# A decoder layer with a mixture of experts: the last two down projections in smaller transfers, and the last expert's order changed

**Profile.** One profiled execution on the slowest core, in us unless ns is written; L12 is line 12 of the kernel. 1 busy time (PEld: TensorE's weight loads), 2 busy tenths in 40 slices (PEclk: granted clock), 3 DMA queues, 4 the chain that ended last, 5 costly groups with the idle time before them and its releaser, 6 DMA issues.

```text
span 1275.9 us, 15455 instructions
## 1 busy us (share of the span) xinstructions
PE 1183.7 (93%) x6205; PEld 626.1 (49%) x6205; DVE 394.6 (31%) x713; ACT 265.8 (21%) x414; POOL 7.5 (1%) x27
## 2 busy tenths in 40 slices
PE   7999999989999999999988889899999989999986
PEld 6998887888634344333333333334433333343422
DVE  5887666546311122111111111212111111121112
ACT  6555445445211111010110001101101010010102
POOL 1000000000000000000000000000000000000000
PEclk9999999999999999999999999989999999999998
DMA  9454323476789999999999999999999999999994
GB/s 314 170 199 140 125 92 122 167 281 260 305 359 428 428 428 428 428 429 429 428 427 429 428 429 428 429 427 427 428 430 429 427 429 425 393 428 430 429 427 182
DMA packets 55078, 454.28 MB, mean 356 GB/s; under 512 B 6332, under 2 KB 6500, under 8 KB 30468
## 3 DMA queue, kind: packets, MB, share of 16 engines
q1 hardware_dynamic: 54864, 453.74, 85.8%
q10 hardware_dynamic: 180, 0.07, 0.0%
HBM read 452.74 MB, written 1.05 MB: 356 GB/s over the span
## 4 chain that ended last, share of the span: by engine, by line
PE 56%; DMA 39%; DVE 2%; issue 1%; ACT 1%; DVEq 0%; SPq 0%; ACTq 0%
DMA ring<-in_moe_w_down 39%; PE ps L880 14%; PE ps L909 12%; PE ps L549 3%; PE ps L551 3%; PE ps L550 3%; PE ps L853 2%; PE ps L564 2%; PE ps L919 2%; PE ps L565 2%; PE ps L566 2%; PE ps L683 1%; PE ps L537 1%; PE ps L891 1%; PE ps L837 1%
## 5 line engine op out<-in xcount | busy, mean ns | idle before, releaser
L909 PE MATMUL ps<-ring,wring 128*64 128x512 f32 x1024 | 232.1, 600 | 53.7 <-DMA ring<-in_moe_w_down 52.3
L880 PE MATMUL ps<-ring,wring 128*64 128x512 f32 x1024 | 225.0, 597 | 0.0
L909 PEld LDWEIGHTS ps<-ring,wring 128*64 128x64 f32 x1024 | 70.4, 137 | 203.0 <-issue 124.1
L997 ACT ACTIVATE wring<-ps 128x512 f32<-128x512 f32 (+1 forms) x105 | 53.0, 521 | 532.3 <-PE ps L880 438.7
L1682 DVE COPY wring<-ps 128x512 f32<-128x512 f32 x32 | 22.1, 691 | 410.7 <-PE ps L880 410.7
L880 PEld LDWEIGHTS ps<-ring,wring 128*64 128x64 f32 x1024 | 72.4, 138 | 141.1 <-issue 141.0
L1690 DVE TENSOR_TENSOR wring<-ps,bguT 128x512 f32<-128x512 f32 x64 | 44.0, 687 | 309.1 <-PE ps L891 309.1
L880 PE MATMUL ps<-mid,wring 128*64 128x512 f32 x512 | 116.6, 609 | 3.6 <-DVE wring L1696 2.4
L997 ACT ACTIVATE ysb<-ps 128x512 f32<-128x512 f32 x36 | 21.5, 598 | 271.3 <-PE ps L909 265.7
L880 PEld LDWEIGHTS ps<-mid,wring 128*64 128x64 f32 x512 | 37.2, 140 | 72.7 <-issue 72.4
L853 PEld LDWEIGHTS ps<-wring 128*128 128x128 f32 x480 | 55.8, 191 | 23.5 <-issue 23.5
(11 more groups left out here) (306 smaller groups left out, 1389.0 us busy)
## 6 DMA issues: line engine op xcount, KB each, us to landing
ring<-in_moe_w_gate_up SPq DMA_DIRECT2D x64, 2048.0 KB, 22.9
ring<-in_moe_w_down SPq DMA_DIRECT2D x64, 2048.0 KB, 25.5
mid<-in_moe_w_gate_up SPq DMA_DIRECT2D x32, 2048.0 KB, 23.3
wring<-in_moe_w_gate_up SPq DMA_DIRECT2D x16, 2048.0 KB, 26.2
hs<-in_moe_w_gate_up SPq DMA_DIRECT2D x16, 2048.0 KB, 27.7
wring<-in_ssd_w_in SPq DMA_DIRECT2D x10, 2048.0 KB, 8.0
wring<-in_xa_w_kv SPq DMA_DIRECT2D x4, 2048.0 KB, 8.5
wring<-in_ssd_w_out SPq DMA_DIRECT2D x4, 2048.0 KB, 7.7
```

Of the source, the lines that this page charges most:

```text
L880: last = mm(ps[a][SLOTS * half:SLOTS * (half + 1), :], xs[:, m, c % 2, :], w[:, kk, c0:c0 + 512], start=s + kk == 0, stop=s + kk == GP)
L909: last = mm(ps[D_BANK][SLOTS * half:SLOTS * (half + 1), :], act[:, k, :], w[:, kk, 512 * half:512 * (half + 1)], start=k == 0, stop=k == K ...
L997: return nc.scalar.activation(out_, in_, func, **kw)
```

**Old kernel.**

- time, median of 3 runs: 1278.32 us (1276.92 to 1278.54)
- the profiled execution's own time: 1277.69 us
- its span in the profile: 1275.9 us
- TensorE matmul busy: 1183.7 us (93%)
- VectorE, ScalarE busy: 394.6 us (31%), 265.8 us (21%)
- moved by DMA: 454.28 MB, mean 356 GB/s
- chain that ended last: TensorE, DMA: 56%, 39%

**Computes.**

```python
def expert_block(args):
    xb, e = args
    gu = xb @ w_gate_up[e] + b_gate_up[e]
    gate = jnp.minimum(gu[..., :D_FF], SWIGLU_LIMIT)
    up = jnp.clip(gu[..., D_FF:], -SWIGLU_LIMIT, SWIGLU_LIMIT)
    act = (up + 1.0) * (gate * jax.nn.sigmoid(gate * SWIGLU_ALPHA))
    return act @ w_down[e] + b_down[e]
...
out = jnp.zeros((t, d), h.dtype).at[row_tok].add(ys * row_gate[:, None].astype(ys.dtype), mode='drop')
```

**Patch.** The four last transfers of 2 MB become eight of 1 MB, each with a semaphore of its own, and TensorE waits for each piece where it needs it. In the last pair of experts the scatter rows and the sums of expert 31 are turned right behind its gate-up, ahead of the down of expert 30. The turned scatter rows and the swiglu's result get places of their own (`scatT_end`, `act_end`). The down of expert 31 runs in two parts, with the scatter of expert 30 between them.

```diff
+        act_end = part(wring, 0, 512, r="p (k s) -> p k s", k=KD)
+        scatT_end = part(wring, 512, 768)
...
             for n in range(2 * DP):
                 sp.wait_ge(gu_used, GP * (NE - 2) + n + 1)
-                sp.dma_start(dn_last(n), dn_dram[NE - 2 + n // DP, n % DP, :, :, :]).then_inc(dl_ready[n], 16)
+                for kk in (0, 2):
+                    sp.dma_start(dn_last(n)[:, kk:kk + 2, :],
+                                 dn_dram[NE - 2 + n // DP, n % DP, :, kk:kk + 2, :]).then_inc(dl_ready[2 * n + kk // 2], 16)
...
                         n = DP * final + s
-                        pe.wait_ge(dl_ready[n], 16)
...
+                        if final is not None and kk % 2 == 0:
+                            pe.wait_ge(dl_ready[2 * n + kk // 2], 16)
...
-            regular(PAIRS - 1, 1, False, 0)
-            scatter_transpose(PAIRS - 1, 2)
-            down(PAIRS - 1, 1, 1)
-            scatter(PAIRS - 1, 1)
+            i = PAIRS - 1
+            scatter_transpose(i, 1)
+            pe.wait_ge(gate_b, 2 * i + 1)
+            pe.wait_ge(up_b, 2 * i + 1)
+            gate_up(i, 1)
+            pe.wait_ge(scat_ok, 2 * i + 2)
+            for t in range(TC):
+                last = tr(ps[G_BANK][:, P * t:P * (t + 1)], scat[:, t, :], ident)
+            last.then_inc(st_ps, 1)
+            transposes(i, 1)
+            down(i, 0, 0)
+            pe.wait_ge(y_ok, 2 * i + 1)
+            pe.wait_ge(act_ok, 2 * i + 2)
+            for s in range(DP):
+                w = dn_last(DP + s)
+                for kk in range(4):
+                    k = 4 * s + kk
+                    if kk % 2 == 0:
+                        pe.wait_ge(dl_ready[2 * (DP + s) + kk // 2], 16)
+                    for half in range(2):
+                        last = mm(ps[D_BANK][SLOTS * half:SLOTS * (half + 1), :], act_end[:, k, :],
+                                  w[:, kk, 512 * half:512 * (half + 1)], start=k == 0, stop=k == KD - 1)
+                last.then_inc(dn_used, 1)
+                if s == 0:
+                    scatter(i, 0)
+            pe.wait_ge(sT_ok, 2 * i + 2)
+            scatter(i, 1, scatT_end)
...
-            regular(PAIRS - 1, 1, False)
-            scatter_out(PAIRS - 1, 2)
-            down_out(PAIRS - 1, 1)
+            i = PAIRS - 1
+            scatter_out(i, 1)
+            gate_out(i, 1)
+            act_.wait_ge(st_ps, 2 * i + 2)
+            fn(scatT_end, ps[3][:, 0:SEQ], ACT.Copy).then_inc(sT_ok, 1)
+            sigmoid(i, 1)
+            down_out(i, 0)
+            down_out(i, 1)
...
-            regular(PAIRS - 1, 1, False)
+            i = PAIRS - 1
+            dve.wait_ge(st_ps, 2 * i + 1)
+            scatter_rows(NE - 1, NE - 1)
+            up_out(i, 1)
+            swiglu(i, 1, NE - 1, act_end)
```

More of the change, by code:

```diff
@@ L215, in build @@
         d_ready = [sem(f"d_ready{s}") for s in range(DP)]
-        dl_ready = [sem(f"dl_ready{s}") for s in range(2 * DP)]
+        dl_ready = [sem(f"dl_ready{s}") for s in range(4 * DP)]
         (par_ps, par_sb, std, normed, nt_ps, nt_dve, nt_act, dt_ps, dt_e, dt_s, da_ok, ac_ps,
@@ L911, in down, with scatter @@
                     last.then_inc(dn_used, 1)
-            def scatter(i, c):
+            def scatter(i, c, rows=scatT):
                 pe.wait_ge(y_ok, 2 * i + (c + 1))
@@ L918, in scatter @@
                         r = slice(SLOTS * half, SLOTS * (half + 1))
-                        mm(ps[4 + 2 * half + t][:, :], scatT[r, P * t:P * (t + 1)], ysb[r, :], start=False, stop=True,
+                        mm(ps[4 + 2 * half + t][:, :], rows[r, P * t:P * (t + 1)], ysb[r, :], start=False, stop=True,
                            skip_group_check=True)
@@ L1683, in up_out, with swiglu @@
                               ps[1][:, :].rearrange("p (q j) -> p j q", j=4)).then_inc(gus_dve, 1)
-            def swiglu(i, c, expert):
+            def swiglu(i, c, expert, dst=act):
                 b4 = bguT[:, ds(expert * 16, 16)].rearrange("p (a h j) -> p a j h", a=2, h=2)
@@ L1701, in swiglu @@
                 dve.wait_ge(sg_ok, 2 * i + (c + 1))
-                v.tensor_tensor(act[:, :, :].rearrange("p (h j) s -> p j h s", h=2), gu[:, 1, :, :, :],
+                v.tensor_tensor(dst[:, :, :].rearrange("p (h j) s -> p j h s", h=2), gu[:, 1, :, :, :],
                                 sg[:, :, :, :], ALU.mult).then_inc(act_ok, 1)
```

**Estimate beforehand.** Bound by the weight stream until 1240 us, then by TensorE's dependent chain; its terms summed to 2.6 us won, or 4.3 with the clock kept up, about even chances, giving 1275.0 us, range 1273.0 to 1276.9.

**Outcome.** Change in run time: -0.25%.

| | before | after |
|---|---|---|
| time, median of 20 runs | 1276.89 us (1272.52 to 1281.33) | 1273.84 us (1270.14 to 1275.73) |
| span of the profiled execution | 1275.9 us | 1273.6 us |
| end of the last gate-up to start of the last scatter (the tail) | 23.80 us | 20.71 us |

The ratio of the times is 0.9975, with a 95% interval of 0.9966 to 0.9984: about 3.2 us faster (2.0 to 4.3). Single runs of either kernel spread over 5 us and more, so the comparison of the two traces goes by the tail, which leaves out what differs ahead of it: in the six traces of this document the last gate-up ends anywhere from 1237.92 to 1240.81 us. The tail starts where the last gate-up matmul ends (its row's start and length added: 1236.43 + 3.65 = 1240.08 us before, 1237.16 + 3.65 = 1240.81 us after) and ends where the last scatter starts (1263.88 in the earlier trace rows, and 1261.52).

What follows compares the result with a forecast made beforehand.

Steps and rivals of the forecast that it cites:

- The time, 1275.0 us and "faster": Whole kernel: 1275.0 us, range 1273.0 to 1276.9; faster by over 0.2% (2.6 us) 0.66, within 0.2% 0.30, slower 0.04.
- two sums: Chain to the last scatter: 2.6 us won with the clock as it was, 4.3 if kept up; about even chances.
- the sum of 4.3: Same chain at full clock: first down ends at 1249.1, chain at 1259.6, 4.3 us won; about even chances.
- Turns into the gap, swiglu beside the down, one more wait for the result copy: Around expert 30's down: turns (1.09 and 0.44 us) and 1.32 us swiglu idle leave the chain; copy wait adds 0.70.
- The clock might stay up if the gap is filled: First down: filling the 2.60 us idle gap may keep the clock up, ending it at 1249.1 instead of 1250.8.
- "The last weights have landed by about 1255": End of the weight stream: landed before the last down begins at 1256.10, so data is no longer what it waits for.
- the third pair of pieces is there by 1250.1: Weights in the tail: estimated back from the end at 1255, with 1 MB taking 2.45 us at 430 GB/s.
- The way to be slower: a lower rate with 1 MB: Weight stream: 1 MB transfers lower its rate, last piece some 9 us later, about 1279 to 1281 us; slower 0.04.

**Why the prediction was right or wrong.**

The main cause: in the tail, from the end of the last gate-up to the start of the last scatter, the kernel waits for weights and for a chain of small steps in turn, and the change shortens both. The tail was 23.80 us before and is 20.71 us after. Starting each quarter of a down on its own 1 MB gave 1.89 us of it when it was done alone. Turning the last expert's sums and doing its swiglu behind its own gate-up gave 1.23 us alone. Both together gave 3.09. These shares are read from one trace each; in time neither part alone is clear of noise, at 0.9992 (0.9978 to 1.0006) and 0.9994 (0.9981 to 1.0007) of the kernel before, and only the whole change is, at 0.9975 (0.9966 to 0.9984). What remains in the changed kernel is bound by the arrival of weights up to 1253.25 us of the trace.

- **The time, 1275.0 us and "faster".** Measured were 1273.84 us and a ratio of 0.9975, about 3.2 us won. The 1275.0 was 3.3 us below 1278.32, the median of three runs; over 20 runs the kernel before took 1276.89, which accounts for the 1.2 us between the forecast time and the measured one. The 3.3 us lay between two sums, 2.6 us with a clock that falls in the first down and 4.3 with full clock. The clock stayed at full, and the tail shrank by 3.09: against the sum of 4.3, the first down took 0.49 us longer (7.58 against 7.09) and the first half of the second 0.65 longer (4.20 against 3.55), both with a wait for weights inside, and the other terms 0.07 together. That a value between the two cases came close is luck.
- **Turns into the gap, swiglu beside the down, one more wait for the result copy.** This held. Both turns end at 1242.76, 1.95 us behind the last gate-up, and the wait until the down's result is copied out of PSUM is 0.70 us as priced. But its worth was forecast without the weights: with this order alone, the transfers left at 2 MB, TensorE stood 1.35 and 1.34 us until two of them landed, and 1.23 us were won, not the 2.6 or more of the sums.
- **The clock might stay up if the gap is filled, and would then be worth 1.7 us (8.78 less 7.09 us for the first down).** It did stay up: the granted clock is 1.00 through the first down, where before it had fallen to 0.50 (1.2 of 2.4 GHz) from 1244 to 1247 after 2.60 us of idling. The size failed in the old kernel. With nothing but 14 transposes, whose result nobody reads, put into its gap the clock stayed at 1.00 and the tail shrank by 0.31 us, because TensorE, done sooner with the first 2 MB, waited 1.15 us for the second. What the clock is worth inside the changed kernel was not run; by estimate it is about 1.0 us, the 1.7 less the 0.27 and 0.40 us that its downs wait for weights anyway. The Trainium skill, "TensorE: Matmul & The Clock Gate", "Part 1: The HAM clock gate", says that a monitor of TensorE's activity sets its clock to one of two levels. The trace before agrees: from 1240 to 1258 its windows show 1.00 or 0.50, and 0.80 in the one in which the clock fell (1243 to 1244).
- **"The last weights have landed by about 1255", so that data is no longer what TensorE waits for, and the third pair of pieces is there by 1250.1.** This is the step that failed most. It was read from the bytes moved, which fall to 217 GB/s in 1254 to 1256 (344 in the first of the two microseconds, 90 in the second). The issue rows say that the last transfer landed at 1257.2 and the third at 1252.3; in the kernel after, the sixth piece came at 1253.25, 12.4 us behind the last gate-up where the forecast had 10.0. In the trace before, the weights' queue goes on in single packets behind the fall: its last of 16 KB starts at 1256.15 and its very last, of under 512 bytes, at 1256.8. The Trainium skill, "DMA: Bandwidth & Descriptors", says in "Queues, rings and completion order" that one copy is split over up to 16 engines, and in "Why a DMA increments its semaphore by 16 and not by 1" that only the full count means that all data has landed. The trace agrees in that the landing lies 2.2 us behind the start of the microsecond with 90 GB/s; which engine came last is not shown.
- **What the small transfers bring.** The forecast had no term for them beyond that the third pair "holds up neither case for long". Alone they brought 1.89 us of tail, the larger share. The first down starts 0.19 us behind gate-up instead of 2.60 us, and what is left of it behind the landing of its last piece takes 1.94 us. With 2 MB it took 4.1 us in the kernel before (1247.4 to 1251.46), and 3.65 where the 14 transposes kept the clock up; so the smaller pieces, and not the clock, make most of the difference.
- **The way to be slower: a lower rate with 1 MB.** It did not come. The last piece landed 17.3 us behind the last gate-up, against 17.1 with 2 MB.

The down in two parts, with a scatter between them, is not where the gain lies: with the scatter put ahead of the whole down the time was 0.9979 of the kernel before (0.9966 to 0.9992), against 0.9975 (0.9966 to 0.9984) for the change.

**What to carry to other kernels.**

At the end of a weight stream read the landing of each transfer from its issue row, not from the fall of the byte rate, and put every step of the new chain behind the landing that it needs before adding up. If the last transfers are what the tail waits for, smaller ones with a semaphore each let the work begin on the first part and leave less of it behind the last. A clock that falls while the engine will wait for data anyway can cost little: in the old kernel 0.31 of the 1.7 us were won back by keeping it up, and the rest was lost again in the next wait.

**What the runs showed of the hardware that was not expected.**

- The eight issues of 1 MB took 0.33 to 8.05 us each, together 29.9 of the 30.95 us that they span on SyncE's queue. The four of 2 MB took 0.33 to 1.49 us each, together 2.8 of 11.79 us. It cost nothing here, as the last piece was issued 25.3 us before it landed and the pieces landed 2.5 us apart throughout.
- Fourteen more transposes on TensorE, 1.75 us together in a gap, came with 3.9 us more of issue time some 25 us later, at the matmul behind the branch that ends the experts (5.36 us against 1.43), and the kernel's median rose by 4.0 us (1276.7 to 1280.68). The other kernels had 1.41 to 1.61 us at this place. Each trace has two transfers around there on the queue that the profile names instruction: in the other five the matmul starts some 2.5 us behind the first of them and ahead of the second, and with the 14 transposes it starts 2.8 us behind the second (1267.47 to 1270.27). That points at the loading of instructions, but no run tried it.
